# Decode attention of a hybrid trunk: pair 0's value products put inside pair 1's key turns, the values of 2 asked for between its key groups

## The chip, the cores and the metric

One core of one Trainium2 chip. The metric is device time in microseconds of one execution of the program. The core's engines are TensorE (PE), VectorE (DVE), ScalarE (ACT), GpSimd (POOL) and SyncE (SP); each works through its own instruction list and waits for the others only at semaphores.

## The reference, cut to what matters

One decoder layer for a prompt of 256 tokens and for eight sample sequences of 8 new tokens, each with 1024 cached positions in pages of 128. The part that the change touches is the attention of the eight samples, in two groups of 8 heads of width 64, fox and moba, each with its own cache of keys and values:

```python
s = einsum('bqhd,bthd->bhqt', q, k_all) * HEAD_DIM ** -0.5   # fox: + cumulative log-forget bias
p = softmax(where(mask, s, -inf))                            # moba: T5 bias, best 3 of the past blocks + own
out = einsum('bhqt,bthd->bqhd', p, v_all)
```

Everything is float32. After it come the output projection, a hierarchical mixture of 32 experts, and the final norm.

## The kernel before, in words

The kernel text calls the work on one sample sequence a pair p (both head groups together), p = 0 to 7. For each p it needs 4 MB of cached keys and 4 MB of cached values, gathered by page.

**Buffers.** `ring` has three slots of 4 MB. Slot 0 holds keys: its first half the fox keys of a sequence, its second half the moba keys (group g = 0 and 1). There is one such slot only, so the keys of p + 1 may come in, half by half, when PE has turned that half of p. Slots 1 and 2 hold values, of even and odd p; the values of p may come in when the products of p - 2 are done.

**POOL** asks for all of this (L610 to L643). `load_rows` issues two indirect DMAs of 1 MB each per group, so keys of one p are four DMAs and values four more. `load_keys(p)` waits for `kt_tp`, the count of turned banks, 16 per p and 8 per group; `load_values(p)` waits for `v_done` >= p - 1. POOL's list is strictly in order: keys 0, values 0, values 1, keys 1, then for each p from 2 on its keys, then its values. A wait holds up everything behind it.

**PE**, per p (L1829 to L1925): `turn_keys(p)` turns the keys by multiplying with the identity, 16 banks of 4 turns (L1841), 8 for each group. They go through the four PSUM banks 4 to 7, so bank j needs the copy of bank j - 4 to be done. `pair_scores(p)` (L1844 to L1863) adds the bias tables and the scores into banks 0 to 2. `prompt_square_sums` (L1903) stands there for p = 0 and 1. `turn_pair(p)` (L1871, L1873) turns the exponentials, and `pair_values(p)` (L1884, L1889) multiplies them with the values and signals `v_done`; `turn_output(p)` (L1897) turns the result. The order, written out by hand at the end, is: turns of 0, scores of 0, and then for each p: turns of p + 1, output of p - 1, scores of p + 1, weights and values of p.

**DVE** copies the odd banks of turned keys (L1278) and **ACT** the even ones (L850), into `kt`. For each p, DVE computes maxima, dropped block and bias when the scores are done (`pair_bias`, L1280 to L1299), ACT then takes the five exponentials (`pair_exp`, L856 and L860) and copies the turned weights (`pair_turned`, L866, L869); DVE has `pair_sums`, `pair_scaled` (L1312, which signals `o_set`) and `pair_output` (L1320). In both lists the order is written out too. ACT's, in the loop, is: keys of p + 1, turned weights of p, `pick` of p + 2, exponentials of p + 1. `turn_pair` uses banks 4, 6 and 7, which is why it waits for the copies of the turned keys ahead of it (L1867, L1868).

**SP** starts the load of the output weights when the last keys are turned (L464) and those of the first experts when all value products are done (L479).

Of the kernel before, what the change touches and what calls it, by code (L numbers as in the profile page):

```python
# [31 lines left out]
NB = 8  # L32
# [97 lines left out]
def trunk_kernel(nc, ins, outs):  # L130
# [16 lines left out]
    with ExitStack() as ctx:  # L147
# [409 lines left out]
        def _(pool):  # L557
# [57 lines left out]
                                            bass.IndirectOffsetOnAxis(v_row[:, 2 * p + q:2 * p + q + 1], 0)  # L615
                                            ).then_inc(inc, 16)

            def load_keys(p):
                for g in range(2):
                    if p == 0:  # L620
                        pool.wait_ge(ring_free[0], 4)
                    else:
                        pool.wait_ge(S["kt_tp"], 16 * (p - 1) + 8 * (g + 1))
                    load_rows(cache_k[g], slot[0][:, 4096 * g:4096 * g + 4096], p, k_in[g])
# [13 lines left out]
            pool.wait_ge(S["out_moba"], 16 * 6)  # L638
            nc.gpsimd.memset(q_blk[:, 1], 0.0).then_inc(S["q_zero"], 1)
            load_keys(1)  # L640
            for p in range(2, NB):
                load_keys(p)
                load_values(p)  # L643

# [68 lines left out]
        def _(act):  # L713
# [171 lines left out]
            pick(1)  # L885
            turned_keys(1, 0, 8)
            pair_exp(0)
            turned_keys(1, 8, 16)
            for p in range(NB):
                if 0 < p < NB - 1:  # L890
                    turned_keys(p + 1, 0, 16)
                if p < 2:
                    prompt_squares(p)
                if p == 2:
                    prompt_roots()
                pair_turned(p)
                if p + 2 < NB:
                    pick(p + 2)
                if p + 1 < NB:
                    pair_exp(p + 1)  # L900
# [135 lines left out]
        def _(v):  # L1036
# [234 lines left out]
            v.wait_ge(S["cb_mm"], 1)  # L1271
            nc.vector.tensor_copy(gate_bias, ps[2][:, 64:68]).then_inc(S["cb_done"], 1)

            def turned_keys(p):
                for j in range(1, 16, 2):
                    v.wait_ge(S["kt_tp"], 16 * p + j + 1)
                    dst, src = key_evac(p, j)
                    nc.vector.tensor_copy(dst, src).then_inc(S["kt_v"], 1)  # L1278
# [43 lines left out]

            turned_keys(0)
            pair_bias(0)
            for p in range(NB):
                if p + 1 < NB:
                    turned_keys(p + 1)
                pair_sums(p)
                if p:
                    pair_output(p - 1)  # L1330
                if p == 3:
                    for g in range(2):
                        v.wait_ge(S["sqrt_done"], 2 + g)
                        link(nc.vector.reciprocal(mr_p[g], mr_p[g]))
                if p == 4:
                    for k in range(KC):
                        stt(oT[:, k, 0:NP], oT[:, k, 0:NP], parT[:, 64 + k:65 + k], mr_p[k // PC], ALU.mult, ALU.mult
                            ).then_inc(S["on_done"], 1)
                if p + 1 < NB:
                    pair_bias(p + 1)  # L1340
                if p < 2:
                    v.wait_ge(S["ossq"], p + 1)
                    ts(mr_p[p], ps[5][:, 0:NP], 1.0 / W, EPS, ALU.mult, ALU.add).then_inc(S["var_done"], 1)
                pair_scaled(p)
            pair_output(NB - 1)


# [237 lines left out]
        def _(pe):  # L1585
# [240 lines left out]
                    prompt_transpose(2 * p - 1)  # L1826


            def turn_keys(p):  # L1829
                for g in range(2):  # L1830
                    pe.wait_ge(k_in[g], 16 * 2 * (p + 1))
                    kd = slot[0][:, 4096 * g:4096 * g + 4096].rearrange("p (q t n) -> p q t n", q=2, t=4)
                    for k in range(8):
                        c, q = k // 2, k % 2
                        j = 8 * g + k
                        if j == 1 and 2 <= p < 4:
                            pe.wait_ge(S["var_done"], p)
                        if j >= 4:
                            pe.wait_ge(S["kt_v" if j % 2 else "kt_a"], 8 * p + (j - 4) // 2 + 1)
                        for t in range(4):  # L1840
                            last = tp(ps[4 + k % 4][:, t * P:(t + 1) * P], kd[:, q, t, c * P:(c + 1) * P], ident)  # L1841
                        last.then_inc(S["kt_tp"], 1)
# [21 lines left out]

            def turn_pair(p):
                pe.wait_ge(S["p_exp"], p + 1)
                pe.wait_ge(S["kt_a"], 8 * min(p + 2, NB))  # L1867
                pe.wait_ge(S["kt_v"], 8 * min(p + 2, NB))  # L1868
                for q in range(2):
                    for t in range(4):  # L1870
                        last = tp(ps[6 + q][:, t * P:(t + 1) * P], p_nat[:, 512 * q + P * t:512 * q + P * t + P], ident)  # L1871
                    last.then_inc(S["p_tp"], 1)
                tp(ps[4][0:NS, 0:P], p_nat[:, D:], ident).then_inc(S["p_tp"], 1)  # L1873
# [37 lines left out]
            turn_keys(0)  # L1911
            pe.wait_ge(S["cb_done"], 1)
            pair_scores(0)
            for p in range(NB):
                if p + 1 < NB:
                    turn_keys(p + 1)
                if p:
                    turn_output(p - 1)
                if p + 1 < NB:
                    pair_scores(p + 1)  # L1920
                if p < 2:
                    prompt_square_sums(p)
                turn_pair(p)
                pair_values(p)
            turn_output(NB - 1)  # L1925


# [204 lines left out]
```

## Time and profile before

| | |
|---|---|
| median of 3 runs | 719.05 us (715.91 to 719.47) |
| the profiled execution, its own time | 718.84 us |
| its span in the profile | 717.1 us |
| mean granted TensorE clock | 0.938 of full |
| busy: PE, DVE, ACT, POOL | 605.5, 307.7, 186.0, 138.2 us |
| bytes moved | 232.86 MB, mean 325 GB/s |

The span is the time from the first to the last record of the profile. All times in the rows below are microseconds from the start of that span. A row of a timeline merges neighbouring instructions of one line: start, length, engine, line, operation, names, count, and in brackets how long the engine had been idle before and who released it. PEld is the loading of weights into TensorE, which overlaps its matmuls.

### The profile page before, as it was taken

What the parts mean: (1) busy time and instruction counts of PE and PEld (TensorE: products, weight loads), DVE (VectorE), ACT (ScalarE), POOL (GpSimd) and SP (SyncE); (2) the same over time, 40 slices, a digit from 0 to 9 for tenths busy, and PEclk for the clock granted to TensorE, in tenths of its full rate; (3) what the DMA queues carried; (4) which work ended last, traced back from release to release, by engine and by line L of the source; (5) the groups of instructions that cost most, each with busy time, mean ns of one, the idle gap of its engine ahead of it and who ended that gap; (6) DMA issues with size and microseconds to landing.
All of it is one profiled execution on the core that took longest, in us unless ns stands there. A gap on an engine that the chain in (4) does not pass through costs nothing.

```text
span 717.1 us, 11521 instructions
## 1 busy us (share of the span) xinstructions
PE 605.5 (84%) x4502; PEld 380.8 (53%) x4502; DVE 307.7 (43%) x776; ACT 186.0 (26%) x480; POOL 138.2 (19%) x175
## 2 busy tenths in 40 slices
PE   4869997999679899899998999689999787787820
PEld 2446654664446677566666889555555343343400
DVE  1321310212684565477553236655444433433327
ACT  1302000000583454543443116212112111111114
POOL 3030400022202243323420000312232212221110
PEclk9979999999999999999999999699999999999975
DMA  9999666886704659999997928779999999999952
GB/s 305 409 373 369 192 258 254 335 366 235 279 30 165 262 232 382 422 415 404 415 408 301 418 110 310 248 287 398 416 416 415 417 417 416 417 416 416 381 188 90
DMA packets 48603, 232.86 MB, mean 325 GB/s; under 512 B 6556, under 2 KB 6732, under 8 KB 32044
## 3 DMA queue, kind: packets, MB, share of 16 engines
q1 hardware_dynamic: 30730, 147.11, 51.9%
q0 software_dynamic: 14624, 77.41, 27.9%
q10 hardware_dynamic: 3202, 7.70, 2.9%
q8 instruction: 32, 0.52, 0.3%
q14 instruction: 15, 0.12, 0.0%
HBM read 221.35 MB, written 16.59 MB: 332 GB/s over the span
## 4 chain that ended last, share of the span: by engine, by line
PE 50%; DMA 23%; SPq 13%; DVE 6%; issue 2%; ACT 2%; POOL 1%; ACTq 1%; POOLq 0%; DVEq 0%
DMA ring<-cache_moba_k,v_row 11%; PE ps L1729 9%; PE ps L2032 8%; PE ps L1841 5%; PE ps L1937 5%; SPq L503 5%; SPq L504 5%; DMA ring<-w_in 4%; PE ps L1738 4%; PE ps L2041 4%; DMA ring<-w 3%; SPq L508 3%; DMA ring<-w_ada 3%; PE ps L1626 2%; PE ps L1861 1%
## 5 line engine op out<-in xcount | busy, mean ns | idle before, releaser
L2032 PE MATMUL ps<-ring,work 128*64 128x256 f32 x704 | 87.1, 404 | 18.1 <-DMA ring<-w 15.5
L2032 PEld LDWEIGHTS ps<-ring,work 128*64 128x64 f32 x704 | 53.7, 145 | 57.2 <-issue 24.0
L1729 PE MATMUL ps<-xh,ring 128*128 128x320 f32 x256 | 73.6, 446 | 6.6 <-DMA ring<-w_in 6.6
L1841 PE MATMUL ps<-cst,ring 128*128 128x128 f32 x512 | 62.4, 283 | 7.4 <-DMA ring<-cache_moba_k,v_row 3.4
L1841 PEld LDWEIGHTS ps<-cst,ring 128*128 128x128 f32 x512 | 59.0, 146 | 12.4 <-DMA ring<-cache_moba_k,v_row 4.7
L1518 DVE TENSOR_SCALAR work<-work 128x128 f32<-128x128 f32 x32 | 15.0, 470 | 117.8 <-ACT work L951 117.8
L1729 PEld LDWEIGHTS ps<-xh,ring 128*128 128x128 f32 x256 | 49.6, 196 | 28.9 <-DMA ring<-w_in 6.8
L1278 DVE COPY work<-ps 128x512 f32<-128x512 f32 x64 | 44.1, 691 | 23.1 <-PE ps L1841 23.1
L676 POOL DMA_INDIRECT scr_y<-work,y_row x32 | 31.3, 979 | 110.1 <-DVE work L1529 93.7
L850 ACT COPY work<-ps 128x512 f32<-128x512 f32 x64 | 37.3, 589 | 36.2 <-PE ps L1841 36.0
L951 ACT ACTIVATE work<-ps 128x128 f32<-128x128 f32 x32 | 8.9, 277 | 129.6 <-PE ps L2032 129.6
L2041 PE MATMUL ps<-ring,work 128*64 128x512 f32 x176 | 42.4, 604 | 0.0
L1127 DVE TENSOR_SCALAR work<-ps 128x320 f32<-128x320 f32 (+1 forms) x10 | 5.3, 531 | 79.6 <-PE ps L1729 59.2
L1937 PE MATMUL ps<-xh,ring 128*128 128x256 f32 (+2 forms) x192 | 38.6, 362 | 0.0
L1937 PEld LDWEIGHTS ps<-xh,ring 128*128 128x128 f32 x192 | 31.6, 191 | 6.7
L614 POOL DMA_INDIRECT ring<-cache_fox_k,v_row x16 | 15.1, 944 | 97.8 <-PE ps L1626 61.0
L614 POOL DMA_INDIRECT ring<-cache_fox_v,v_row x16 | 15.0, 936 | 92.3 <-PE ps L1889 62.3
L670 POOL COPY work<-work 128x512 f32 x31 | 18.9, 611 | 65.1 <-PE ps L2032 56.3
L962 ACT COPY work<-ps 64x512 f32<-64x512 f32 x31 | 17.9, 578 | 51.0 <-PE ps L2041 51.0
L1518 DVE RECIPROCAL work<-work 128x128 f32<-128x128 f32 x32 | 30.5, 953 | 1.1
L1884 PE MATMUL ps<-ring,work 128*32 128x256 f32 x512 | 29.3, 380 | 1.8 <-ACT work L866 1.8
L751 ACT ACTIVATE work<-ps 128x320 f32<-128x320 f32 (+1 forms) x10 | 4.7, 469 | 97.0 <-PE ps L1729 71.0
(398 smaller groups left out, 913.0 us busy)
## 6 DMA issues: line engine op xcount, KB each, us to landing
ring<-w SPq DMA_DIRECT2D x66, 1024.0 KB, 22.4
ring<-w_ada SPq DMA_DIRECT2D x4, 4096.0 KB, 13.8
work<-w SPq DMA_DIRECT2D x15, 1024.0 KB, 22.8
xh<-w SPq DMA_DIRECT2D x10, 1024.0 KB, 22.7
ring<-w_ada SPq DMA_DIRECT2D x4, 2048.0 KB, 13.7
ring<-w_in SPq DMA_DIRECT2D x2, 4096.0 KB, 34.5
ring<-w_in SPq DMA_DIRECT2D x2, 2048.0 KB, 28.1
ring<-w_out SPq DMA_DIRECT2D x1, 4096.0 KB, 17.1
```

Of the source, the lines that this page charges most:

```text
L503: sp.dma_start(w1_of[k], expert_at(w1, e, "o (p k) n -> p (o k) n")).then_inc(inc, 16)
L504: sp.dma_start(w3_of[k], expert_at(w3, e, "o (p k) n -> p (o k) n")).then_inc(inc, 16)
L614: pool.indirect_dma_start(dst[:, 2048 * q:2048 * q + 2048], None, rows, bass.IndirectOffsetOnAxis(v_row[:, 2 * p + q:2 * p + q + 1], 0)).t ...
L676: pool.indirect_dma_start(y_halves, bass.IndirectOffsetOnAxis(y_row[:, e:e + 1], 0), y_last if e == NE - 1 else y_st[:, e % 2, :], None, b ...
L850: nc.scalar.copy(dst, src).then_inc(S["kt_a"], 1)
L1278: nc.vector.tensor_copy(dst, src).then_inc(S["kt_v"], 1)
L1518: steps = [lambda: ts(s, s, 1.0, None, ALU.add), lambda: nc.vector.reciprocal(s, s), lambda: tt(s, s, a, ALU.mult), lambda: tt(hid[:, par, ...
L1729: last = mm(ps[r % 4][:, 0:NT], wv[:, k, col:col + P], hT[:, k, :], start=(k == 0), stop=(k == KC - 1))
L1841: last = tp(ps[4 + k % 4][:, t * P:(t + 1) * P], kd[:, q, t, c * P:(c + 1) * P], ident)
L1937: last = mm(ps[OUT_BANK[r]][:, 0:t1 - t0], wv[:, k, m * P:(m + 1) * P], oT[:, k, t0:t1], start=(k == 0), stop=(k == KC - 1))
L2032: last = mm(o, h_cur[:, par, c, :], w[:, c, f], start=(c == 0), stop=(c == KC - 1))
L2041: last = mm(ps[2 + par][BLK * hf:BLK * hf + BLK, :], hid_t[:, par, f, :], w2_rows[k][f][:, 512 * hf:512 * hf + 512], start=(f == 0), stop= ...
```

## The change

Pair 0's turned weights and value products are taken out of the loop and put between the fox half and the moba half of pair 1's key turns, on PE, on ACT (`pair_turned(0)`) and on DVE (`pair_sums(0)`, `pair_scaled(0)`). The prompt's first square sums stay where they were, behind the scores of 1, and are now followed directly by the turns of 2. `turn_pair(0)` waits for 12 copies by each engine in place of 16. On POOL, the list of asks for sequence 2 becomes: fox keys, values, moba keys. All else, and the order for p from 1 on, stays.

```diff
--- before.py
+++ after.py
@@ -615,8 +615,8 @@
                                             bass.IndirectOffsetOnAxis(v_row[:, 2 * p + q:2 * p + q + 1], 0)
                                             ).then_inc(inc, 16)
 
-            def load_keys(p):
-                for g in range(2):
+            def load_keys(p, groups=(0, 1)):
+                for g in groups:
                     if p == 0:
                         pool.wait_ge(ring_free[0], 4)
                     else:
@@ -638,7 +638,10 @@
             pool.wait_ge(S["out_moba"], 16 * 6)
             nc.gpsimd.memset(q_blk[:, 1], 0.0).then_inc(S["q_zero"], 1)
             load_keys(1)
-            for p in range(2, NB):
+            load_keys(2, (0,))
+            load_values(2)
+            load_keys(2, (1,))
+            for p in range(3, NB):
                 load_keys(p)
                 load_values(p)
 
@@ -885,6 +888,7 @@
             pick(1)
             turned_keys(1, 0, 8)
             pair_exp(0)
+            pair_turned(0)
             turned_keys(1, 8, 16)
             for p in range(NB):
                 if 0 < p < NB - 1:
@@ -893,7 +897,8 @@
                     prompt_squares(p)
                 if p == 2:
                     prompt_roots()
-                pair_turned(p)
+                if p:
+                    pair_turned(p)
                 if p + 2 < NB:
                     pick(p + 2)
                 if p + 1 < NB:
@@ -1271,8 +1276,8 @@
             v.wait_ge(S["cb_mm"], 1)
             nc.vector.tensor_copy(gate_bias, ps[2][:, 64:68]).then_inc(S["cb_done"], 1)
 
-            def turned_keys(p):
-                for j in range(1, 16, 2):
+            def turned_keys(p, j0=0, j1=16):
+                for j in range(j0 + 1, j1, 2):
                     v.wait_ge(S["kt_tp"], 16 * p + j + 1)
                     dst, src = key_evac(p, j)
                     nc.vector.tensor_copy(dst, src).then_inc(S["kt_v"], 1)
@@ -1322,11 +1327,15 @@
 
             turned_keys(0)
             pair_bias(0)
+            turned_keys(1, 0, 8)
+            pair_sums(0)
+            pair_scaled(0)
+            turned_keys(1, 8, 16)
             for p in range(NB):
-                if p + 1 < NB:
-                    turned_keys(p + 1)
-                pair_sums(p)
                 if p:
+                    if p + 1 < NB:
+                        turned_keys(p + 1)
+                    pair_sums(p)
                     pair_output(p - 1)
                 if p == 3:
                     for g in range(2):
@@ -1341,7 +1350,8 @@
                 if p < 2:
                     v.wait_ge(S["ossq"], p + 1)
                     ts(mr_p[p], ps[5][:, 0:NP], 1.0 / W, EPS, ALU.mult, ALU.add).then_inc(S["var_done"], 1)
-                pair_scaled(p)
+                if p:
+                    pair_scaled(p)
             pair_output(NB - 1)
 
 
@@ -1826,8 +1836,8 @@
                     prompt_transpose(2 * p - 1)
 
 
-            def turn_keys(p):
-                for g in range(2):
+            def turn_keys(p, groups=(0, 1)):
+                for g in groups:
                     pe.wait_ge(k_in[g], 16 * 2 * (p + 1))
                     kd = slot[0][:, 4096 * g:4096 * g + 4096].rearrange("p (q t n) -> p q t n", q=2, t=4)
                     for k in range(8):
@@ -1864,8 +1874,9 @@
 
             def turn_pair(p):
                 pe.wait_ge(S["p_exp"], p + 1)
-                pe.wait_ge(S["kt_a"], 8 * min(p + 2, NB))
-                pe.wait_ge(S["kt_v"], 8 * min(p + 2, NB))
+                turned = 8 * min(p + 2, NB) if p else 8 + 4
+                pe.wait_ge(S["kt_a"], turned)
+                pe.wait_ge(S["kt_v"], turned)
                 for q in range(2):
                     for t in range(4):
                         last = tp(ps[6 + q][:, t * P:(t + 1) * P], p_nat[:, 512 * q + P * t:512 * q + P * t + P], ident)
@@ -1911,8 +1922,12 @@
             turn_keys(0)
             pe.wait_ge(S["cb_done"], 1)
             pair_scores(0)
+            turn_keys(1, (0,))
+            turn_pair(0)
+            pair_values(0)
+            turn_keys(1, (1,))
             for p in range(NB):
-                if p + 1 < NB:
+                if p and p + 1 < NB:
                     turn_keys(p + 1)
                 if p:
                     turn_output(p - 1)
@@ -1920,8 +1935,9 @@
                     pair_scores(p + 1)
                 if p < 2:
                     prompt_square_sums(p)
-                turn_pair(p)
-                pair_values(p)
+                if p:
+                    turn_pair(p)
+                    pair_values(p)
             turn_output(NB - 1)
```

## Rows read from the trace of the kernel before

**Rows 1.** Windows by stage: length; busy PE, PEld, DVE, ACT, POOL; clock, DMA share, GB/s.

```profile
226.00:262.00 36.00, 32.96 (x306) 22.58 (x305) 17.96 (x44) 15.48 (x44) 8.42 (x9) 0.95 0.63 241
262.00:306.00 44.00, 41.08 (x425) 28.51 (x424) 23.34 (x59) 22.58 (x56) 17.68 (x19) 1.00 0.99 405
306.00:366.00 60.00, 57.22 (x607) 38.63 (x606) 40.08 (x94) 25.09 (x69) 20.72 (x23) 1.00 1.00 411
258.20:279.00 20.80, 20.58 (x211) 14.50 (x211) 11.48 (x29) 9.96 (x27) 7.49 (x8) 1.00 0.91 369
```

**Rows 2.** Chain of waits: start us, us, what.

```profile
267.18 15.69 DMA ring<-cache_moba_k,v_row
...
288.14 16.53 DMA ring<-cache_moba_k,v_row
...
365.19 3.71 PE ps L1841 x32
```

**Rows 3.** Timeline of PE: start us, us, instructions, idle time before them.

```profile
237.91 6.69 PE L1841 MATMUL ps<-cst,ring 128*128 128x128 f32 x44 [2.81 <-DVE work L1278]
244.43 0.33 PE L1849 MATMUL ps<-work 128*128 128x64 f32 x2
...
250.77 1.13 PE L1903 MATMUL ps<-work,cst 128*128 128x256 f32 x4
...
252.60 1.04 PE L1871 MATMUL ps<-cst,work 128*128 128x128 f32 x8
...
258.12 7.20 PE L1841 MATMUL ps<-cst,ring 128*128 128x128 f32 x64
265.16 0.38 PE L1897 MATMUL ps<-cst,work 128*128 128x128 f32 x2
...
279.07 7.56 PE L1841 MATMUL ps<-cst,ring 128*128 128x128 f32 x64
```

**Rows 4.** Timeline of DVE and ACT, same columns.

```profile
237.17 0.68 DVE L1278 COPY work<-ps 128x512 f32<-128x512 f32 x1
...
239.04 0.59 ACT L850 COPY work<-ps 128x512 f32<-128x512 f32 x1 [3.32 <-PE ps L1841]
239.52 0.48 ACT L856 ACTIVATE work<-ps,p_half 128x256 f32<-128x256 f32 x1
...
241.52 0.23 ACT L860 ACTIVATION_READ_ACCUMULATOR work<-ps,p_half 128x1 f32 x1
...
255.43 0.47 ACT L856 ACTIVATE work<-ps,p_half 128x256 f32<-128x256 f32 x1 [0.38 <-DVE p_half L1299]
```

**Rows 5.** Timeline of POOL, same columns.

```profile
240.02 0.94 POOL L614 DMA_INDIRECT ring<-cache_fox_k,v_row  x1 [11.05 <-PE ps L1841]
...
258.49 0.94 POOL L614 DMA_INDIRECT ring<-cache_fox_v,v_row  x1 [11.45 <-PE ps L1889]
...
264.70 0.93 POOL L614 DMA_INDIRECT ring<-cache_fox_k,v_row  x1 [0.30 <-issue]
...
279.44 0.94 POOL L614 DMA_INDIRECT ring<-cache_fox_v,v_row  x1 [11.32 <-PE ps L1889]
```

**Rows 6.** Windows around the edit, columns as in rows 1.

```profile
218.50:221.50 3.00, 3.00 (x17) 3.00 (x15) 1.38 (x2) 1.07 (x3) 0.00 (x0) 0.50 0.00 0
239.00:242.00 3.00, 3.00 (x17) 3.00 (x15) 1.49 (x3) 2.96 (x12) 1.67 (x2) 0.50 0.19 27
242.00:243.00 1.00, 1.00 (x9) 1.00 (x8) 0.30 (x2) 0.81 (x2) 0.20 (x1) 0.80 0.69 172
254.00:260.00 6.00, 6.00 (x89) 4.36 (x90) 2.72 (x9) 4.18 (x16) 1.20 (x2) 1.00 0.01 3
```

**Rows 7.** DMA issues at 258.49 and at 264.70: last number, us to landing.

```profile
ring<-cache_fox_v,v_row POOLq DMA_INDIRECT x1, 5.7
...
ring<-cache_fox_k,v_row POOLq DMA_INDIRECT x1, 13.1
```

**Rows 8.** Waits, 226 to 392 us: total us, times, longest.

```profile
PE ps L1841 <- DMA ring<-cache_moba_k,v_row: 3.4, 4, 1.3
```

## The prediction

> **What bounds the kernel now.** I read the windows by stage first [rows 1], then the chain of waits [rows 2], then the timelines of PE, of DVE and ACT, and of POOL around the edit [rows 3 to 5]. From 262 us on, the DMA engines are full (share 0.99, then 1.00); in 226 to 262 they are at 0.63. The chain runs through the last key transfer of each pair from 267.18 on [rows 2]: landed at 282.87 (sequence 3), 304.67 (sequence 4), and turned from 365.19 for sequence 7, so (365.19 - 304.67) / 3 = 20.2 us a pair. PE is nearly as full: from the start of sequence 2's turns at 258.12 to the end of pair 1's products at 279.07 it works without a wait (20.6 of 20.8 us busy) [rows 1, 3]. So two loops of about 20 us are coupled. DMA runs while POOL has permission to ask, and permission comes from PE: a key group may be overwritten when PE has turned it, a value slot when PE has multiplied it.
>
> The changed place has idle DMA: keys of 2 are asked for from 240.02, values of 2 only at 258.49, when pair 0's products end [rows 5]; in 254 to 260 nothing moves [rows 6]. The change asks for those values earlier. The question is when the next permission comes, that of the values of 3, asked for at 279.44.
>
> **The change, step by step**, in us of the profiled execution (718.84, against a median of 719.05; 0.2 apart, so the same sum serves both).
>
> 1. Up to the fox half of sequence 1's turns nothing differs. POOL's ask follows the PE end that permits it by 279.44 - 279.07 = 0.37, so that half ends at 240.02 - 0.37 = 239.65.
>
> 2. New: PE next turns pair 0's weights, which need the exponentials. ACT ends them at 241.52 + 0.23 = 241.75 [rows 4]. Before, the moba turns covered this; now PE idles from 239.65 to 241.8.
>
> 3. Turning the weights and multiplying took 252.60 to 258.12, 5.5 us, at full clock [rows 3]; that gives 247.3. But this time lies in a slow stretch. Before, PE stood still for 2.8 us ahead of 237.91, waiting for DVE [rows 3], and from 239 its granted clock was 0.50, that is 1.2 GHz, until 242.4 (0.80 in 242 to 243 is 0.4 us at half); 218.5 to 221.5, after a sparse stretch, is the other case [rows 6]. The clock came back with PE busy all the while; with 2.15 us of idle time in that stretch I expect one more of the kind, to about 245.7. Of 241.8 to 245.7, about 3 us is PE work done at half speed: 1.5 lost. Products end at 248.8, not 258.12.
>
> The Trainium skill (TensorE: Matmul & The Clock Gate, Part 4) says of PE transposes that the full clock does not engage for them. Here it came back at 242.4, while PE did nothing but the turns of L1841, so this trace does not agree. By that rule a slow stretch in step 6 would last through all 32 moba turns and cost 3.5 us, not 1.0: 728.3 for the sum below.
>
> 4. POOL asks for the values of 2 at 249.2, 9.3 earlier. The order on its queue is now: fox keys, values, then moba keys, so those keys are the fifth and sixth transfers of a burst that starts from an empty queue. In the burst before, begun at 258.49, the first took 5.7 and the sixth, asked at 264.70, took 13.1 [rows 5, 7]: 264.70 + 13.1 - 258.49 = 19.3 after the start. Moba keys of 2 land at 249.2 + 19.3 = 268.5. (Before, they were asked ahead of the values and had landed long before use.)
>
> 5. PE meanwhile: 32 moba turns of 1, half of 258.12 to 265.16 = 3.5, to 252.3; scores of 1, 244.43 to 250.77 = 6.3, to 258.7; square sums 1.8, to 260.5. Then it begins the turns of 2, which before began at 258.12. Here a cover is gone. Before, weights and products of pair 0 stood between the scores and these turns, while DVE made the bias and ACT the exponentials. Now, from the end of scores, ACT's first exponential is 255.43 - 250.77 = 4.7 away (263.4) and they take 241.75 - 239.52 = 2.2 (265.6); only then does ACT copy the first turned bank (0.59, [rows 4]), at 266.2. PE fills four banks, 16 turns of 0.11 us (7.04 / 64), 1.8 us, and stands still from 262.3 to 266.2. The same is seen today on a smaller scale: DVE, busy with the bias of pair 0, makes its first copy at 237.17, and PE waits for it until 237.91 [rows 3, 4]. The rest of the fox half ends at 268.0. So two new waits, evacuation and moba keys (268.5), end together; only the later counts.
>
> 6. Moba turns of 2 run 268.5 to 272.0, or 273.0 if the 4 us of idle time bring another slow stretch, which I price at 1.0 (bounds: 0, and 1.7, half a stretch of 3.4). Before they ended at 265.16: 7.8 later. What follows (output turn, scores of 2, square sums, products of 1) is unchanged, 265.16 to 279.07. So that ends at 286.9, and the values of 3 are asked for at 287.3, not 279.44.
>
> 7. From there DMA decides. Keys of 3 will have landed, the queue is empty again; eight asks from an empty queue took 282.87 - 258.49 = 24.4. So the last keys of 4 land at 287.3 + 24.4 = 311.7, before 304.67: 7.0 later. (Of 7.8, 0.8 comes back: with the queue still in use, the same burst took 304.67 - 279.44 = 25.2.) After this nothing is changed and DMA is full, so the delay is carried: PE's waits for moba keys are 3.4 us in four pairs [rows 8], too little slack, and it is DMA that is late. w_out, the experts and the rest start from events at the stage's end and shift with it.
>
> Moved at no cost: the sums and the scale of pair 0 on DVE and the copies of its turned weights on ACT are the same instructions, and lie beside PE's products or moba turns as before; with that cover gone they would be part of step 3. The bound from below: if neither wait nor clock cost anything, the values of 3 would be asked for at 279.44 as now, from an empty queue, and 303.8 against 304.67 gains 0.8.
>
> Sum: 718.84 + 7.0 = **725.8 us**.
>
> **Rivals.**
>
> *A. Same mechanism, no extra slow clock.* Products end at 247.3, moba keys land at 267.0, turns of 2 end at 270.5, values of 3 asked for at 284.8, keys of 4 landed at 309.2: +4.5, 723.4. For it: the idle piece ahead of step 3, 2.15, is shorter than the 2.8 us that preceded a fall. Against: two of two sparse stretches were followed by one.
>
> *B. The early ask wins.* The stage is DMA-bound from 262, and in 254 to 260 it is idle [rows 6]; filled by values of 2, everything after comes 6 earlier: 712.8. It decides at one point: the values of 3 must be asked for before the keys of 3 have landed, as at 279.44 against 282.87 now. The Trainium skill (DMA: Bandwidth & Descriptors, Rules for kernel authors) speaks for it: issue a DMA early, compute, wait late. Against: that permission is PE's, PE works without a gap from 258.12 to 279.07, and no step of the change shortens this. It takes away idle DMA before 260 and returns it after 278.
>
> *C. Waits half hidden.* If the burst lands earlier than the one measured and ACT slips its copies in sooner, the turns of 2 end 2 to 3 later than now, less the 0.8 that an empty queue gives back: +1.2 to +2.2, 720.0 to 721.0. Against: evacuation alone, without the keys, already gives 268.0.
>
> *D. More of it.* PE, idle more often, stays at 1.2 GHz for two or three stretches more, 1.5 to 1.7 each by steps 3 and 6: 7.0 + 3 to 5 is +10 to +12, 729 to 731. For it, both falls in the trace followed idle pieces; against it, PE is dense again from the moba turns of 2 on.
>
> **How the numbers follow.** Forecast 0.52 (724.5 to 728), A 0.20, C with nothing gained 0.13, D 0.09, B 0.06. A measurement here tells about 0.5%, 3.6 us, from no change. A lies just outside it, and I give a quarter of it to "same". Slower 0.76, same 0.18, faster 0.06. The range runs from 720.5 (part of C) to 729.5 (part of D); it leaves B out.
>
> **What would show it.** Right: PE idle some 2 us before the weights' turn (L1871) near 240, clock 0.50 there beyond 243; first value ask near 249; PE idle about 4 us in the fox turns of 2, ended by ACT or DVE copies, and moba keys of 2 landing near 268; DMA idle for some 7 us before the values of 3 are asked for near 287. Wrong: that ask before 281, or DMA full from 250 on. Should that ask come late and the stage still end on time, then step 7, that DMA carries the delay, is what failed.

## The result, and the profile after

The changed kernel takes 724.49 us (median of 15 runs) against 719.47 (15 runs) for the kernel before: ratio 1.007, 95% interval 1.0048 to 1.0091, that is 5.0 us more (3.5 to 6.5). One of the 15 runs of the changed kernel took 1551.32 us; it is in the median, but not in the ratio and its interval. The prediction was 725.8, slower with 0.76. The result lies at the lower edge of the main forecast's range (724.5 to 728) and about as near to rival A's 723.4, so the time alone doesn't tell the two apart; the trace below does. The profiled execution is one of the longer ones: own time 726.14, span 724.3, clock 0.941, so 7.2 more span than the one of before.

The windows by stage of the changed kernel, columns as in [rows 1] and [rows 6], with some around the edit:

```profile
226.00:262.00 36.00, 31.23 (x283) 19.38 (x282) 14.24 (x31) 11.78 (x32) 9.97 (x11) 0.91 0.73 278
262.00:306.00 44.00, 39.80 (x414) 27.31 (x412) 24.73 (x67) 22.48 (x57) 11.24 (x12) 1.00 0.78 305
306.00:366.00 60.00, 55.12 (x570) 37.56 (x566) 38.67 (x86) 25.03 (x67) 22.46 (x24) 1.00 1.01 409
...
240.00:246.00 6.00, 4.05 (x23) 2.95 (x25) 1.43 (x4) 4.04 (x14) 1.88 (x2) 0.50 0.44 160
246.00:247.00 1.00, 1.00 (x17) 0.44 (x12) 0.00 (x0) 0.00 (x0) 0.00 (x0) 0.72 0.98 344
262.00:270.00 8.00, 4.24 (x36) 3.53 (x35) 5.32 (x15) 4.36 (x14) 0.47 (x1) 1.00 0.78 329
249.00:252.00 3.00, 3.00 (x38) 2.18 (x31) 1.18 (x2) 0.97 (x2) 1.28 (x2) 1.00 0.08 30
254.00:260.00 6.00, 6.00 (x55) 2.06 (x55) 0.49 (x1) 1.75 (x6) 2.81 (x3) 1.00 0.99 380
283.00:289.00 6.00, 6.00 (x90) 4.36 (x90) 2.62 (x9) 4.17 (x16) 1.26 (x2) 1.00 0.02 4
```

Look at the last but one number, the DMA share. The hole of 254 to 260 [rows 6] is filled (0.01 has become 0.99), 226 to 262 moves more (0.63 has become 0.73), and 262 to 306 loses more than that: 0.99 has become 0.78. A new hole stands at 283 to 289. The change moved the idle DMA to a later place and made it longer in sum.

The timeline of PE of the changed kernel around the edit, columns as in [rows 3] (the turns L1841 are now L1851, the weights L1871 are L1882, the products L1884 and L1889 are L1895 and L1900):

```profile
218.78 8.85 PE L1851 MATMUL ps<-cst,ring 128*128 128x128 f32 x64
...
233.81 2.40 PE L1851 MATMUL ps<-cst,ring 128*128 128x128 f32 x20
239.03 2.19 PE L1851 MATMUL ps<-cst,ring 128*128 128x128 f32 x12 [2.82 <-DVE work L1283]
243.17 1.97 PE L1882 MATMUL ps<-cst,work 128*128 128x128 f32 x8 [1.95 <-ACT work L863]
...
245.28 4.26 PE L1895 MATMUL ps<-ring,work 128*32 128x256 f32 x64
...
250.04 3.71 PE L1851 MATMUL ps<-cst,ring 128*128 128x128 f32 x32
253.59 0.33 PE L1859 MATMUL ps<-work 128*128 128x64 f32 x2
...
261.76 0.60 PE L1851 MATMUL ps<-cst,ring 128*128 128x128 f32 x4
264.89 1.53 PE L1851 MATMUL ps<-cst,ring 128*128 128x128 f32 x12 [2.53 <-DVE rstd L1352]
267.30 1.97 PE L1851 MATMUL ps<-cst,ring 128*128 128x128 f32 x16 [0.88 <-ACT work L853]
269.61 3.71 PE L1851 MATMUL ps<-cst,ring 128*128 128x128 f32 x32 [0.35 <-DMA ring<-cache_moba_k,v_row]
273.16 0.38 PE L1908 MATMUL ps<-cst,work 128*128 128x128 f32 x2
...
287.07 7.21 PE L1851 MATMUL ps<-cst,ring 128*128 128x128 f32 x64
...
307.25 3.71 PE L1851 MATMUL ps<-cst,ring 128*128 128x128 f32 x32 [0.94 <-DMA ring<-cache_fox_k,v_row]
312.31 3.71 PE L1851 MATMUL ps<-cst,ring 128*128 128x128 f32 x32 [1.35 <-DMA ring<-cache_moba_k,v_row]
```

This execution reached the turns of 1 at 233.81, 1.1 us later than the one of before (232.69), through differences ahead of the changed code; so I count from there, and call that moment T0. From T0 to the start of the turns of 3 (the moment at which the values of 3 may be asked for) it takes 287.07 - 233.81 = 53.26 us, against 279.07 - 232.69 = 46.38 before: 6.88 more. The rows divide it completely:

| piece of PE's list | before | after | more |
|---|---|---|---|
| turns of 1, both halves | 244.43 - 232.69 = 11.74 | (241.22 - 233.81) + (253.59 - 250.04) = 10.96 | -0.78 |
| waiting for the exponentials of 0 | 0 | 1.95 | +1.95 |
| weights and products of 0 | 258.12 - 252.60 = 5.52 | 250.04 - 243.17 = 6.87 | +1.35 |
| turns of 2 | 265.16 - 258.12 = 7.04 | 273.16 - 261.76 = 11.40 | +4.36 |

(The fox half ends where the wait of 1.95 begins, 243.17 - 1.95 = 241.22.) The slow clock (0.50 in 240 to 246) has moved from the moba turns of 1 to weights and products of 0, and is longer. The 4.36 of the last line are three waits in a row: 2.53 for DVE, 0.88 for ACT, 0.35 for the moba keys, and small pieces (0.6).

The timeline of POOL of the changed kernel:

```profile
250.42 0.94 POOL L614 DMA_INDIRECT ring<-cache_fox_v,v_row  x1 [6.74 <-PE ps L1900]
...
255.39 0.94 POOL L614 DMA_INDIRECT ring<-cache_moba_k,v_row  x1 [0.30 <-issue]
256.63 0.94 POOL L614 DMA_INDIRECT ring<-cache_moba_k,v_row  x1 [0.30 <-issue]
...
287.44 0.94 POOL L614 DMA_INDIRECT ring<-cache_fox_v,v_row  x1 [11.66 <-PE ps L1900]
```

Against [rows 5], the values of 2 are asked for 8.1 us earlier (258.49, now 250.42) and those of 3 8.0 us later (279.44, now 287.44). These are plain times; counted from T0, it is 9.2 earlier and 6.9 later. And ACT and DVE of the changed kernel ahead of PE's two waits in the turns of 2:

```profile
264.54 0.47 ACT L859 ACTIVATE work<-ps,p_half 128x256 f32<-128x256 f32 x1 [8.79 <-DVE p_half L1304]
...
266.55 0.22 ACT L863 ACTIVATION_READ_ACCUMULATOR work<-ps,p_half 128x1 f32 x1
266.64 1.09 ACT L853 COPY work<-ps 128x512 f32<-128x512 f32 x2
...
264.42 0.42 DVE L1352 TENSOR_SCALAR rstd<-ps 128x256 f32<-128x256 f32 x1
```

ACT had nothing to do for 8.79 us, since DVE's bias was not ready; then it made the five exponentials, and only then copied the two banks for which PE waited. Before, PE worked on the weights and products of 0 during just this time.

### The profile page after: what moved, and what is told of

Same layout as the page of the kernel before. It is cut to its first block, busy times and chain, and to the rows that moved or that the text cites. A ratio compares the mean times of both kernels' runs of the same rounds, so it can differ in the third digit from the quotient of the medians.

```text
span 724.3 us, 11522 instructions
## 1 busy us (share of the span) xinstructions
PE 605.3 (84%) x4502; PEld 377.1 (52%) x4502; DVE 307.9 (43%) x776; ACT 186.0 (26%) x480; POOL 138.1 (19%) x175
## 4 chain that ended last, share of the span: by engine, by line
PE 48%; DMA 28%; SPq 10%; DVE 7%; ACT 3%; issue 2%; POOL 1%; ACTq 1%; POOLq 0%; DVEq 0%
DMA ring<-cache_moba_k,v_row 10%; PE ps L1739 9%; PE ps L2048 8%; DMA ring<-w 7%; PE ps L1953 5%; PE ps L1851 5%; DMA ring<-w_ada 4%; DMA ring<-w_in 4%; PE ps L2057 4%; SPq L503 4%; SPq L504 3%; PE ps L1636 2%; PE ps L1748 2%; SPq L508 2%; PE ps L1895 2%
## 5 line engine op out<-in xcount | busy, mean ns | idle before, releaser
L2048 PE MATMUL ps<-ring,work 128*64 128x256 f32 x704 | 88.8, 410 | 18.1 <-DMA ring<-w 15.2
L1851 PE MATMUL ps<-cst,ring 128*128 128x128 f32 x512 | 62.0, 281 | 13.2 <-DMA ring<-cache_moba_k,v_row 4.9
L1851 PEld LDWEIGHTS ps<-cst,ring 128*128 128x128 f32 x512 | 57.9, 144 | 18.9 <-DMA ring<-cache_moba_k,v_row 6.1
L1895 PE MATMUL ps<-ring,work 128*32 128x256 f32 x512 | 29.9, 386 | 1.5 <-ACT work L869 1.5
L1871 PE MATMUL ps<-work 128*32 128x512 f32 x256 | 29.8, 592 | 0.0
```

Of the source, the lines that this page charges most:

```text
L1871: last = mm(ps[q][32 * c:32 * c + 32, :], q_blk[:, g, p, c, :], kt[g][:, c, 512 * q:512 * q + 512], start=False, stop=(g == 1))
L1895: mm(ps[3][32 * c:32 * c + 32, 0:2 * P].rearrange("p (g n) -> p g n", g=2), p_turn[:, q, t, 32 * c:32 * c + 32], vv[:, q, t, :, c * P:(c + ...
L2048: last = mm(o, h_cur[:, par, c, :], w[:, c, f], start=(c == 0), stop=(c == KC - 1))
```

## The experiments

All were run beside the kernel before. They came in four series: kernels 1, 3, 4 and 5; then 2, 6 and 7; then 8; then 9 and 10. Moments are from the profiled execution of each, counted from its own T0; a ratio is against the kernel before of its own series. The ratios and intervals are worked out from all single runs; they aren't quotients of the medians and differ from these by up to 0.3% (kernel 3: 1.0083, its medians 722.59 / 718.75 = 1.0053). Differences of a few tenths of a per cent between two kernels should be read with that in mind.

| kernel | ratio [95%] | products of 0 end | turns of 3 start | moba turns of 4 start | last output turn starts |
|---|---|---|---|---|---|
| before | 1 | 25.43 | 46.38 | 72.03 | 155.75 |
| changed | 1.0070 [1.0048, 1.0091] | 16.23 | 53.26 | 78.50 | 164.52 |
| changed, asks as before | 1.0089 [1.0059, 1.0120] | 16.24 | 52.69 | 78.32 | 162.71 |
| products of 0 before scores of 1 | 1.0083 [1.0052, 1.0114] | 18.34 | 51.91 | 76.96 | 161.22 |
| before, gaps filled | 0.9978 [0.9950, 1.0006] | 25.08 | 46.03 | 72.13 | 158.01 |
| changed, gaps filled | 1.0082 [1.0061, 1.0103] | 14.66 | 51.94 | 77.08 | 162.70 |
| before, only new asks | 1.0233 [1.0198, 1.0268] | 25.79 | 65.14 | 90.40 | 174.73 |
| before, copies handed | 0.9984 [0.9955, 1.0014] | 23.64 | 44.59 | 70.76 | 154.55 |
| changed, copies handed | 1.0038 [1.0012, 1.0064] | 15.08 | 52.09 | 77.14 | 162.30 |
| before, handed and filled | 0.9935 [0.9908, 0.9963] | 23.30 | 44.25 | | 155.47 |
| the same, again | 0.9967 [0.9943, 0.9992] | 23.78 | 44.73 | 70.55 | 154.79 |
| changed, handed and filled | 1.0027 [1.0002, 1.0051] | 12.53 | 51.68 | 76.04 | 160.34 |

(In the first run of the kernel handed and filled, both halves of the turns of 4 stand in one row of the timeline, so the start of the moba half can't be read.)

My theory was the one of the prediction: the loss comes from the order on PE, which takes away what covered DVE and ACT ahead of the turns of 2, with a smaller part from the wait for the exponentials of 0 and the clock after it. Rivals: the late moba keys (the order of asks), and the split of the turns of 1.

**1. The changed kernel with the asks of before.**

```diff
-            load_keys(2, (0,))
-            load_values(2)
-            load_keys(2, (1,))
-            for p in range(3, NB):
+            for p in range(2, NB):
```

> The changed kernel with POOL's asks for sequence 2 in the old order (both key groups, then values); PE, ACT and DVE as changed. Theory 'cover' (two waits end together: ACT's first copy behind the exponentials of 1, and the moba keys): the moba keys of 2 now land before 262, but the fox half of the turns of 2 still ends about 9.3 us after the scores of 1, so only the 0.35 us that PE waited for moba keys comes back: at most 1 us faster than the changed kernel, ratio to before 1.005 to 1.009. Rival 'late keys' (the moba keys behind the values on POOL's list are the cause): PE's turns of 2 run without a wait, 4 to 5 us come back, ratio 1.000 to 1.002.

Measured 724.37 us. The timeline of PE of this kernel, the turns of 2:

```profile
258.97 0.60 PE L1848 MATMUL ps<-cst,ring 128*128 128x128 f32 x4
262.10 1.53 PE L1848 MATMUL ps<-cst,ring 128*128 128x128 f32 x12 [2.52 <-DVE rstd L1349]
264.50 5.46 PE L1848 MATMUL ps<-cst,ring 128*128 128x128 f32 x48 [0.88 <-ACT work L850]
```

The ratio, 1.0089, is within what the theory gave (1.005 to 1.009) and not what the rival gave. The wait for the keys is gone (48 turns in one row), those for DVE and ACT stand as they were, and the turns of 3 start 0.57 earlier (52.69). So late keys cost the changed kernel about half a microsecond at that place, and the order of asks is not the cause. It doesn't help either: the interval of this kernel overlaps that of the changed one.

**2. The new asks alone, in the kernel before.**

```diff
-            for p in range(2, NB):
+            load_keys(2, (0,))
+            load_values(2)
+            load_keys(2, (1,))
+            for p in range(3, NB):
```

> The kernel before with the changed order of POOL's asks for sequence 2 alone (fox keys, values, moba keys); PE, ACT and DVE in the old order. Theory: POOL stands at the values until pair 0's products end at 258, so the moba keys of 2 are fifth and sixth of a burst begun at 258.5 and land 19.3 later, at 277.8; PE needs them at 262, waits some 16 us, and the last keys of 4 land about 15 us later than before: 732 to 736. Rival (POOL's order hardly matters as DMA has idle time there): 719 to 721.

Measured 735.64 us (2 runs), 1.0233, as the theory had it. The timeline of PE of this kernel:

```profile
258.60 3.71 PE L1844 MATMUL ps<-cst,ring 128*128 128x128 f32 x32
278.50 5.70 PE L1844 MATMUL ps<-cst,ring 128*128 128x128 f32 x32 [16.19 <-DMA ring<-cache_moba_k,v_row]
```

and the timeline of POOL:

```profile
258.97 0.94 POOL L614 DMA_INDIRECT ring<-cache_fox_v,v_row  x1 [15.84 <-PE ps L1892]
...
263.93 0.93 POOL L614 DMA_INDIRECT ring<-cache_moba_k,v_row  x1 [0.30 <-issue]
```

The same list of asks costs 16.19 us here and 0.35 in the changed kernel. With the products of 0 at their old place POOL stands for 15.84 us at the values' permission, and the moba keys, which could have been asked for in that time, stand behind it. The two halves of the change belong together: the new order of asks can be borne only because PE gives the permission early.

**3. Products of 0 between the turns of 1 and the scores of 1**, asks as before, no split of the turns.

```diff
-            turn_keys(1, (0,))
+            turn_keys(1)
             turn_pair(0)
             pair_values(0)
-            turn_keys(1, (1,))
```

> Pair 0's turned weights and products stand behind all of the key turns of 1 and before the scores of 1 on PE, ACT and DVE; asks in the old order. Nothing then waits for the exponentials of 0, and moba keys of 2 are early; only the cover between the scores of 1 and the turns of 2 is gone. Theory 'cover': turns of 2 end 4.2 us later than in the kernel before, the last keys of 4 land 3.4 later, ratio to before 1.004 to 1.006. Rival 'split' (the cost is in splitting the turns of 1, the wait for the exponentials of 0 and the slow clock behind it): as fast as before, ratio 0.999 to 1.001.

Measured 722.59 us, 1.0083. The ratio is more than I had expected (1.004 to 1.006), but its interval, from 1.0052, and the quotient of the medians, 1.0053, don't exclude that. The split and the wait for the exponentials of 0 are gone (PE waits 0.87 us for DVE's last copy instead), and the loss is there, since here too nothing stands between the scores of 1 and the turns of 2 but the square sums. The timeline of PE of this kernel, and then its windows:

```profile
261.52 8.44 PE L1847 MATMUL ps<-cst,ring 128*128 128x128 f32 x60 [2.52 <-DVE rstd L1348]
```

```profile
262.00:264.00 2.00, 2.00 (x12) 1.85 (x11) 0.69 (x1) 2.00 (x10) 0.00 (x0) 0.50 0.81 340
264.00:266.00 2.00, 2.00 (x15) 2.00 (x15) 1.05 (x2) 0.96 (x2) 0.00 (x0) 0.71 0.13 53
```

Here the second slow stretch of step 6 did come (0.50, then 0.71): the 60 turns hold hardly any wait, and are slow instead. It cost little net, since PE would have waited for ACT's copy anyway: from the end of the wait for DVE to the end of the turns it takes 269.80 - 261.52 = 8.28 us here, and 269.80 - 262.10 = 7.70 in kernel 1, at full clock. The rival that blamed the split is rejected.

**4 and 5. PE's gaps filled**, in the kernel before and in the changed one: PE turns the identity into a spare bank where it would wait, which leaves the data as they are.

```diff
+            def fill(n):
+                for _ in range(n):
+                    tp(ps[3][:, 0:P], ident, ident)
```

`fill(14)` stands before the sum of the tables that comes ahead of the turns of 0, `fill(22)` in the turns of 1 before bank 5, and in the changed kernel `fill(16)` before `turn_pair(0)`.

> The kernel before with idle turns of the identity into a bank that is free (14 while PE waits for the table sums ahead of the turns of 0, 22 while it waits for DVE's first copy in the turns of 1); results unchanged. Theory 'clock' (the slow stretches at 218 and 239 follow idle time, and turns count as activity): granted clock 1.00 from 218 to 245, turns of 0 take 7.2 us and not 8.85, products of 0 end 3 us earlier; as DMA from then on is asked for by PE's progress, the whole comes 2 to 3 us earlier, ratio 0.996 to 0.997. Rival (turns don't keep the clock up, or the fill delays PE): ratio 1.000 to 1.003.

> The changed kernel with the same fill, and 16 more idle turns while PE waits for the exponentials of 0. Theory 'clock': the slow stretch of 240 to 246.3 disappears; products of 0 end 3.5 to 4 us earlier than in the changed kernel, and as the exponentials, copies and asks behind them move with it, so does the end: 3 to 4 us off, ratio to before 1.001 to 1.003. Rival (the clock costs nothing on the way to the end): as the changed kernel, 1.006 to 1.008.

Measured 717.64 us (0.9978, its interval holds 1) and 724.09 us (1.0082). Windows of the two, 4 first and then 5:

```profile
216.00:245.00 29.00, 26.88 (x239) 21.90 (x240) 16.87 (x35) 13.19 (x34) 6.25 (x7) 1.00 0.50 188
```

```profile
216.00:245.00 29.00, 27.45 (x272) 21.87 (x276) 14.15 (x31) 10.98 (x27) 5.65 (x6) 1.00 0.52 202
```

The clock stayed full in both (1.00, where the kernel before had 0.50 in 239 to 242 [rows 6]). The products of 0 of the changed kernel ended 1.6 us earlier and the moba turns of 4 began 1.4 earlier; but the end didn't follow: my expectation of 3 to 4 us was a miss, and the slow clock near 240 is not what makes the change slow. In the kernel before, the products of 0 ended only 0.35 us earlier, where I had expected 3, and the ratio's interval holds 1 as well as the expected 0.996 to 0.997, so the end decides nothing there. The filling just changed one wait into another, as the timeline of PE of kernel 4 shows:

```profile
237.78 3.27 PE L1847 MATMUL ps<-cst,ring 128*128 128x128 f32 x28 [0.42 <-DVE work L1278]
242.15 1.97 PE L1847 MATMUL ps<-cst,ring 128*128 128x128 f32 x16 [1.10 <-ACT work L850]
```

Of the shorter turns of 0 (7.18 in place of 8.85 us), nothing can be put down to `fill(14)`: kernels 1, 3 and 7, which don't have it, took 7.18 too. The stretch near 240 is clearer. Behind the unfilled stall of 2.8 us the clock fell in all five traces (before, changed, 1, 2, 3), and in kernels 4 and 5, which fill it, it did not. In kernel 6 below, where the stall is gone without filling, it stayed at 1.00 in 236 to 245 too.

**6 and 7. Copies handed over.** The wait of 2.8 us in the turns of 1 comes from DVE, which still works on the bias of 0. So ACT, idle there, copies all fox banks of 1 (and in the kernel before the first two even moba banks too, ahead of the exponentials).

```diff
-            turned_keys(1, 0, 8)
+            turned_keys_at(1, (0, 1, 2, 3, 4, 5, 6, 7, 8, 10))
             pair_exp(0)
-            turned_keys(1, 8, 16)
+            turned_keys_at(1, (12, 14))
```

(The cut is ACT's list in kernel 6; in kernel 7 the first line is `turned_keys_at(1, range(8))`, and the rest stays. DVE's list loses the same banks.)

> The kernel before, with the copies of turned banks handed over where PE stands still for 2.8 us: in the turns of 1, ACT makes all eight fox copies and two moba copies ahead of the exponentials of 0, DVE only the odd moba ones. PE's order and POOL's asks untouched. If, as the theory says, the end of the stage hangs on the time at which PE lets POOL ask (the stall of 2.8 us and the slow clock behind it lie on that path), turns of 1 end about 9.4 us after the scores of 0 and not 11.7, and 2 to 3 us come off the whole: ratio 0.996 to 0.998. Rival (DMA alone sets the pace, PE's stalls before 262 are slack): ratio 0.999 to 1.001.

> The changed kernel with the fox copies of 1 all on ACT, so that the exponentials of 0 end 7.5 us after the scores of 0 and not 9.3. The theory has products of 0 end near 13 us after the scores of 0, not 16.2, but the cover behind the scores of 1 is still gone: PE still idles over 3 us in the fox turns of 2, and the kernel stays about 5 us behind e6_before_handed; ratio to before 1.001 to 1.004. Rival (what the change costs is only the wait for the exponentials of 0): within 1 us of e6_before_handed.

Measured 718.3 us (0.9984, its interval holds 1 and both expectations) and 721.78 us (1.0038). The timeline of PE of kernel 6 and then of kernel 7:

```profile
233.77 3.71 PE L1849 MATMUL ps<-cst,ring 128*128 128x128 f32 x32
239.22 3.71 PE L1849 MATMUL ps<-cst,ring 128*128 128x128 f32 x32 [1.74 <-DMA ring<-cache_moba_k,v_row]
```

```profile
230.69 3.71 PE L1862 MATMUL ps<-cst,ring 128*128 128x128 f32 x32
237.65 1.97 PE L1893 MATMUL ps<-cst,work 128*128 128x128 f32 x8 [3.25 <-ACT work L869]
```

The old stall is gone in both. In the kernel before the moba keys of 1, 1.74 us late, come next; in the changed one the exponentials of 0 do (3.25 in place of 1.95, as PE is there sooner). The products of 0 of kernel 7 ended at 15.08, not near 13: the clock stood at 0.50 through them (237.5 to 243.5), and weights and products took 245.77 - 237.65 = 8.12 us in place of 5.5. So the early slow clock is still in this kernel. The two differ by 0.54% (1.0038 / 0.9984), 3.9 us, with the stall out of both; their medians are 3.5 apart and their means 3.1 (95% interval, worked out from the 12 and 12 runs: 1.0 to 5.3). That speaks against the rival's 1 us, just.

**8 and 9. Both remedies in the kernel before**, run on two occasions: the copies of kernel 6, `fill(14)` at the place that it has in kernel 4, and `fill(12)` before the wait for the moba keys of 1.

> The kernel before, with both remedies together: ACT copies the fox banks of the turns of 1 (as in the version where that alone was done, 0.9984), and PE, where it would stand idle, turns the identity into a spare bank: 14 times before the scores of 0 and 12 times before the moba half of the turns of 1. Theory (the stage is coupled to DMA, an earlier permission is worth at most the idle DMA behind it): products of 0 end about 23.5 us after the scores of 0, keys of 4 turned from about 70.5, about 1.5 earlier than before, and the turns of 0 take 7.2 in place of 8.8 only where the clock was slow there: in all 1 to 3 us, ratio 0.996 to 0.999. Rival (PE's clock and idle time early in the stage bound the whole): both savings reach the end in full, 4 us or more, ratio at or below 0.9945. A second rival: both savings vanish in DMA, 1.000.

> The kernel before with both remedies, word for word the version measured at 0.9935 [0.9908, 0.9963], once more on another occasion. If that result stands, 0.994 to 0.998 with an interval below 1. If it was the spread of few executions, 0.998 to 1.000, as each remedy alone gave (0.9978 and 0.9984).

Measured 715.97 us (0.9935) and 717.17 us (0.9967). Both intervals lie below 1: this version beats the kernel before, by 0.33 to 0.65% (2 to 5 us; by the medians 1.5 and 3.8), and the changed one, measured in another series, by about a percent. Whether it is the 1 to 3 us of the theory or the 4 of its rival stays open: the first result speaks for the rival, the second for the theory, and both come from the same kernel. The trace shows 1.65 us at the turns of 3 (44.73 against 46.38) and 1.5 at the moba turns of 4.

**10. Both remedies in the changed kernel**, in one series with 9.

> The changed kernel with both remedies: ACT copies all fox banks of the turns of 1, PE turns the identity 14 times before the scores of 0 and 26 times where it would wait for the exponentials of 0. The clock should stay full through the products of 0, which then end about 14 us after the scores of 0. Theory (what is left of the loss is the lost cover ahead of the turns of 2, which neither remedy touches): turns of 3 still start about 51 to 52 us after the scores of 0, against 44.6 in the kernel before with the same handing, and it ends 3 to 5 us behind that kernel with both remedies, in the same series. Rival (the clock and the idle time at the exponentials are the loss): it closes to within 1 us of it.

Measured 720.59 us, 1.0027. The timeline of PE of this kernel:

```profile
229.87 3.71 PE L1866 MATMUL ps<-cst,ring 128*128 128x128 f32 x32
233.42 3.00 PE L1852 MATMUL ps<-cst 128*128 128x128 f32 x26
236.82 1.09 PE L1897 MATMUL ps<-cst,work 128*128 128x128 f32 x8 [0.40 <-ACT work L869]
...
254.12 0.60 PE L1866 MATMUL ps<-cst,ring 128*128 128x128 f32 x4
257.24 1.78 PE L1866 MATMUL ps<-cst,ring 128*128 128x128 f32 x12 [2.52 <-DVE rstd L1363]
259.66 8.14 PE L1866 MATMUL ps<-cst,ring 128*128 128x128 f32 x48 [0.63 <-ACT work L853]
267.64 0.38 PE L1923 MATMUL ps<-cst,work 128*128 128x128 f32 x2
```

and its windows:

```profile
262.00:264.00 2.00, 2.00 (x12) 2.00 (x11) 0.99 (x2) 0.59 (x1) 0.40 (x1) 0.50 0.00 0
264.00:266.00 2.00, 2.00 (x14) 2.00 (x13) 0.75 (x2) 0.93 (x2) 1.48 (x2) 0.70 0.37 86
```

This is the cleanest pair. Kernels 9 and 10 differ in where the products of 0 stand, in the asks that go with it, and in the places and numbers of the idle turns; the early stall and the early slow clock are out of both. The products of 0 end at 12.53 in place of 23.78, 11 us sooner, yet the turns of 3 start 6.95 later (51.68 against 44.73), and the kernel is 0.6% (1.0027 / 0.9967), 4.3 us, slower; the medians are 3.4 apart, the means 3.9 (95% interval, worked out from the 12 and 12 runs: 2.2 to 5.7). The turns of 2 take 267.64 - 254.12 = 13.52 us, where 64 turns without a wait take some 7.1: 6.4 of the 6.95 are there.

But not all of that is waiting. The waits are 2.52 for DVE and 0.63 for ACT; behind the first the clock fell, and it was 0.50 from about 258.5 to 265. The turns of 2 of kernel 1, at full clock and with the same order on PE, took 269.80 - 258.97 = 10.83 us, so about 2.7 of the 13.52 are the slow clock. At this place the lost cover by itself costs 10.83 - 7.04 = 3.8 us, and the 2.7 came on top because the clock fell behind its wait. The rival that blamed the early clock and the wait for the exponentials of 0 is rejected: both are out of this pair, and the interval of the difference leaves out the rival's 1 us.

## Why the prediction was right, point by point

The mechanism held: the wait for the exponentials, the slow clock behind it, the lost cover ahead of the turns of 2, and the late permission for the values of 3 are all in the trace, within about 1 us of where they were expected. The size was too big by 2.0 us of 7.0. Half of that is the term of step 6; the other 1.0 is within the interval. Times of the changed kernel are given here less its 1.1 us of late start.

- **Steps 1 and 2.** PE's idle piece before the weights was 1.95 us (2.15 predicted), ended by ACT's exponentials.
- **Step 3.** The slow clock lasted to 246 and a bit (0.72 in 246 to 247), so to about 245.4 (245.7 predicted); products ended at 248.9 (248.8). By kernel 5, where the clock stayed full, the slow clock of this execution is worth 1.6 us at this place (14.66 against 16.23).
- **Step 4.** Values of 2 asked for at 249.3 (249.2). The second moba ask, at 256.63, landed by the chain at 269.57, that is 19.15 after the burst began (19.3).
- **Step 5.** The lost cover is the main term, as said, and the two new waits end together, as said. Its make-up was wrong in one point: I had PE fill four banks before it stopped. In fact it stops after one, since the second bank waits for `var_done`, DVE's reading of the square sums in bank 5, which now stands right behind the bias of 1: 2.53 there, then 0.88 for ACT's copy. The sum, 3.4, is a little less than the one wait of 3.9, and the half ended at 269.26 - 1.1 = 268.1 all the same (268.0), because ACT's first copy decides.
- **Step 6.** This is the term that was mis-sized: a second slow stretch, priced at 1.0 (bounds 0 and 1.7). In the profiled execution it was 0: the clock is 1.00 through 262 to 270, the turns of 2 ended at 272.05 (272.0 without it), and the values of 3 were asked for at 286.3 (287.3 predicted, 286.3 without it). It did come in kernels 3, 7 and 10, and not in 1 and 5. Where it came it cost 0.6 net in 3 and in 7 (8.28 and 8.26 us, against 7.70 in kernel 1, for the same 60 turns with the wait for ACT among them) and 2.7 in 10, which is beyond the upper bound of 1.7. Taken out, the forecast is +6.0, inside the measured 3.5 to 6.5; with it, +7.0, just outside.
- **Step 7.** The moba turns of 4 began at 78.50 after T0 in place of 72.03: +6.5 (7.0 predicted). DMA stood at 0.02 in 283 to 289, the hole foretold. The last output turn of the stage came 164.52 after T0 against 155.75, 8.8 more: the delay was carried, and another 2.3 were added late in the stage in this execution, of which about 1.8 came back by the experts (the first turn of an expert's hidden rows starts at 486.58 against 478.45). That addition isn't the change's: from the moba turns of 4 to the last output turn it is 83.7 us before and 86.0 in the changed kernel, and 85.9 in kernel 4, which is the kernel before with its gaps filled. The medians, 5.0 apart, show less than the +6.5 of this trace; how much of the delay comes back by the end isn't settled.
- **Rival B**, that the early ask wins, was fulfilled in its first half (the hole of 254 to 260 is filled) and failed where the prediction placed the decision: the values of 3 came late, since their permission is PE's. The Trainium skill (DMA: Bandwidth & Descriptors, Rules for kernel authors) wants a DMA issued early and waited for late; here one burst was issued 8.1 us earlier and the next 8.0 later (9.2 and 6.9 from T0), and the later one counted. Rival A (+4.5) is 0.5 from what the medians say, but its condition, full clock in 240 to 246, was not met; and where it was met, in kernel 5, nothing came of it at the end. What spoke against it, that two of two sparse stretches were followed by a fall of the clock, was thin: in kernels 1, 3 and 7 the same stretch ahead of the turns of 0 was followed by none (7.18 us for these turns). Rivals C and D weren't met either: the turns of 2 ended 272.04 - 265.16 = 6.9 us later, not 2 to 3, and no further slow stretch followed in the stage.

What stays open: how much each remedy gives at the end by itself (kernels 4 and 6 give 0.2% each without being clear of nothing, 8 and 9 on the mean 0.5%), and why the second slow stretch comes in some kernels only. A version that keeps the new place of the products and moves DVE's bias of 1 or the variance out of the way wasn't tried; it would be the direct test of the cover, which is shown here by the waits in the traces and by striking out the other causes.

## What to carry to other kernels

Before moving a piece of work to an earlier place on an in-order engine, ask what it was covering there: here 5.5 us of products hid DVE's bias and ACT's exponentials, and without them PE stood for 3.4 us that the earlier transfer didn't pay back. In a loop where DMA waits for permission from PE, the number to work out is not when the first ask comes earlier but when the last permission comes. And an in-order queue of asks must stay in the order in which the permissions come: the same list cost 0.35 us with one order of work, and 16.19 with the other.

## What the runs showed of the hardware that I had not expected

- TensorE's full clock came back while it did nothing but turns, here too: in the kernel with the new asks only, 32 turns behind 16.19 us of idle time took 5.70 us in place of 3.71; the clock was 0.50 in 278 to 281 and 1.00 again before they ended. In kernels 4 and 5 turns of the identity in the gaps held it at 1.00 in 216 to 245. The Trainium skill (TensorE: Matmul & The Clock Gate, Part 4) has the full clock not engage for PE transposes; these traces don't agree.
- The same idle time ahead of the same work is not always followed by a fall: after 2.5 us for DVE in the turns of 2, the clock fell to 0.50 in kernels 3 and 7 (for 3 us and a bit) and 10 (for 6.5 us), and stayed at 1.00 in the changed kernel and in 1 and 5. So such a stretch can't be given a fixed price here: it was 0, 0.6 or 2.7 us.
- Filling PE's gaps with idle turns kept its clock and yet gained at most 0.4 us at the products of 0 in the kernel before (25.08 against 25.43): the clock had not been what PE's next piece of work waited for.
